# A hybrid attention trunk in f32 on one core: compressed-key scores taken from the selected-branch products, their mask added by VectorE

**Profile.** One profiled execution on the slowest core, in us unless ns is written; L12 is line 12 of the kernel. 1 busy time (PEld: TensorE's weight loads), 2 busy tenths in 40 slices (PEclk: granted clock), 3 DMA queues, 4 the chain that ended last, 5 costly groups with the idle time before them and its releaser, 6 DMA issues.

```text
span 1765.6 us, 23121 instructions
## 1 busy us (share of the span) xinstructions
PE 1720.5 (97%) x9214; PEld 1386.6 (79%) x9214; DVE 663.0 (38%) x1408; ACT 717.4 (41%) x1361; POOL 807.9 (46%) x495
## 2 busy tenths in 40 slices
PE   7999999999999999999999999999999999999998
PEld 6888766788688888888878887768877888888886
DVE  2454565251443223321243446651522632233113
ACT  5425666362453222232353357662623622222222
POOL 5356555354143444445524566463541344443552
PEclk9999998999999999999999999999999999999999
DMA  5224111133122222232322230011421222232221
GB/s 192 96 88 133 48 26 25 61 128 123 36 96 72 96 95 96 84 107 95 121 96 95 89 133 27 24 49 60 156 95 37 72 96 95 96 100 92 95 97 70
DMA packets 100758, 154.15 MB, mean 87 GB/s; under 512 B 4348, under 2 KB 76332, under 8 KB 100652
## 3 DMA queue, kind: packets, MB, share of 16 engines
q1 hardware_dynamic: 97532, 147.15, 25.1%
q10 hardware_dynamic: 3120, 5.52, 1.0%
HBM read 150.56 MB, written 2.10 MB: 86 GB/s over the span
## 4 chain that ended last, share of the span: by engine, by line
PE 90%; DVE 4%; POOL 3%; ACT 2%; issue 1%; DMA 0%; POOLq 0%; SPq 0%; ACTq 0%; DVEq 0%
PE banks L1484 25%; PE banks L1486 24%; PE banks L1485 24%; PE banks L1771 4%; PE banks L1749 4%; PE banks L1728 4%; POOL w_lo L721 2%; PE banks L1901 1%; PE banks L1883 1%; PE banks L1721 1%; ACT w_hi L814 1%; PE banks L1514 1%; DVE banks L1174 1%; DVE h L1175 0%; ACT rows L779 0%
## 5 line engine op out<-in xcount | busy, mean ns | idle before, releaser
L721 POOL TENSOR_TENSOR w_lo<-raw,w_hi 128x1024 fp32r<-128x1024 f32 (+2 forms) x264 | 633.9, 2422 | 762.5 <-ACT w_hi L814 762.5
L814 ACT ACTIVATE w_hi<-raw 128x1024 fp32r<-128x1024 f32 (+2 forms) x264 | 259.4, 1026 | 735.2 <-PE banks L1486 721.6
L1484 PE MATMUL banks<-w_hi,a_lo 128*128 128x512 f32 (+1 forms) x864 | 333.5, 386 | 5.8 <-POOL w_lo L721 5.7
L1485 PE MATMUL banks<-w_lo,a_hi 128*128 128x512 f32 (+1 forms) x864 | 330.1, 382 | 0.0
L1486 PE MATMUL banks<-w_hi,a_hi 128*128 128x512 f32 (+1 forms) x864 | 330.1, 382 | 0.0
L1484 PE MATMUL banks<-a_hi,w_lo 128*128 128x512 f32 x768 | 299.6, 390 | 0.0
L1486 PE MATMUL banks<-a_hi,w_hi 128*128 128x512 f32 x768 | 298.8, 389 | 0.0
L1485 PE MATMUL banks<-a_lo,w_hi 128*128 128x512 f32 x768 | 298.8, 389 | 0.0
L1484 PEld LDWEIGHTS banks<-w_hi,a_lo 128*128 128x128 f32 x864 | 162.2, 188 | 42.0 <-POOL w_lo L721 9.2
L1486 PEld LDWEIGHTS banks<-w_hi,a_hi 128*128 128x128 f32 x864 | 162.2, 188 | 31.5
L1485 PEld LDWEIGHTS banks<-w_lo,a_hi 128*128 128x128 f32 x864 | 162.3, 188 | 30.8 <-issue 0.5
(11 more groups left out here) (229 smaller groups left out, 2368.7 us busy)
## 6 DMA issues: line engine op xcount, KB each, us to landing
raw<-in_ffn_w_up SPq DMA_DIRECT2D x44, 1024.0 KB, 5.0
raw<-in_w_in SPq DMA_DIRECT2D x20, 1024.0 KB, 4.9
raw<-in_ffn_w_down SPq DMA_DIRECT2D x20, 1024.0 KB, 4.9
raw<-in_x_wk SPq DMA_DIRECT2D x8, 1024.0 KB, 5.1
raw<-in_x_wv SPq DMA_DIRECT2D x8, 1024.0 KB, 4.9
raw<-in_x_wq SPq DMA_DIRECT2D x8, 1024.0 KB, 5.0
raw<-in_x_wo SPq DMA_DIRECT2D x8, 1024.0 KB, 4.9
raw<-in_cmp_wk SPq DMA_DIRECT2D x4, 1024.0 KB, 5.3
```

The source lines that it names most:

```text
L721: inc(pool.tensor_tensor(lo_half(u, half), raw_half(u, half), hi_half(u, half).bitcast(F32), ALU.subtract), lo_made)
L814: inc(act.activation(hi_half(u, half), raw_half(u, half), ACT.Copy), hi_made)
L1484: pe.matmul(dst, st_lo, mv_hi, start=first, stop=False)
L1485: pe.matmul(dst, st_hi, mv_lo, start=False, stop=False)
```

**Old kernel.**

| | before |
|---|---|
| time, median of 3 (lowest to highest) | 1764.77 us (1764.69 to 1767.69) |
| the profiled execution: its time, its span | 1767.37 us, 1765.6 us |
| PE busy | 1720.5 us (97%) |
| DVE / ACT / POOL busy | 663.0 / 717.4 / 807.9 us |
| chain that ended last | PE 90%, DVE 4%, POOL 3%, ACT 2%, issue 1% |
| granted TensorE clock, mean | 0.989 |

**Reference program.**

```python
NSA_CMP_LEN, NSA_CMP_STRIDE = 32, 16        # 31 compressed keys for 512 tokens
s_c = jnp.einsum('bgrqd,bgnd->bgrqn', qg, kc) * scale
p_c = masked_softmax(s_c, cmp_end[None, :] <= qpos[:, None])
o_c = jnp.einsum('bgrqn,bgnd->bgrqd', p_c.astype(vc.dtype), vc)
...
s_s = jnp.einsum('bgrqd,bgqnld->bgrqnl', qg, k_sel).reshape(B, G, R, Q_BLOCK, topn * SL) * scale
p_s = masked_softmax(s_s, m_s).reshape(B, G, R, Q_BLOCK, topn, SL)
o_s = jnp.einsum('bgrqnl,bgqnld->bgrqd', p_s.astype(vs.dtype), v_sel)
...
o = gc[..., 0:1] * o_c + gc[..., 1:2] * o_s + gc[..., 2:3] * o_w
```

**Modification.** The compressed keys are stored in front of the selected-branch keys in one tile, `nsa_kT`: 32 columns of compressed keys, then 512 of selected keys, then 512 of window keys. The sel items t = 0, 1 and 2 multiply against 32 more columns, so the compressed scores of their queries come out in front of their own scores in the same product. Item t = 3 already fills its bank with 512 columns; its compressed scores come from one more product per half, made in item t = 2. VectorE adds the mask to the compressed scores and writes them into SBUF (one instruction in each of the items t = 0, 1, 2, ahead of the row maxima), and the cmp item reads them from there. The cmp item has no TensorE scores any more; its transposes and value products stay. The identity-and-mask product is gone, and PSUM bank pairs alternate over the items with scores only.

```diff
...
+SCORED = [i for i in range(NI) if KIND[i] != "cmp"]
...
+
+
+def scored(i):
+
+    return i - upto(("cmp",), i)
+
+
+def beside(i):
+
+    return KIND[i] == "sel" and ITEMS[i][1] < T - 1
+
+
+def key_at(i):
+
+    return (2 * CMPP if ITEMS[i][1] == T - 2 else CMPP) if beside(i) else 0
...
-        X = region(2 * KD * S * 4)
+        X = region(2 * KD * S * 4 + CMPP * 4)
...
-        kT = view("kT", [P, 6, S], F32, X + KD * S * 4)
-        cprobT = view("cprobT", [P, 2, 2, P], F32, X + (KD + 6) * S * 4)
...
+        kT = view("kT", [P, 4, S], F32, X + KD * S * 4)
+        nsa_kT = view("nsa_kT", [P, CMPP + 2 * S], F32, X + (KD + 4) * S * 4)
+        cprobT = view("cprobT", [P, 2, 2, P], F32, X + (KD + 6) * S * 4 + CMPP * 4)
...
-        ident_r = new("ident_r", [P, P], F32R)
         causal = new("causal", [P, S + 8])
-        cmp_mask = new("cmp_mask", [P, T, CMPP], F32R)
+        cmp_mask = new("cmp_mask", [P, T, CMPP])
...
-        kcT = new("kcT", [P, CMPP])
...
+        qk = signal("qk", scored(NI))
         n_half = per_half(NI, 0) - 1
+        cmp_kept = signal("cmp_kept", 4 * (T - 1))
...
-        def s_bank(i, hp, n):
-            return bank(2 * (i % 2) + hp, n)
+        def s_bank(i, hp, n, at=0):
+            return bank(2 * (scored(i) % 2) + hp, n, at)
+
+        def keys(row, n, extra=0):
+
+            if row < 4:
+                return kT[:, row, 0:n]
+            at = CMPP + S * (row - 4)
+            return nsa_kT[:, at - extra:at + n]
+
+        def cmp_scores(m):
+
+            return proj[:, m % 2, NKC:NKC + 2 * T * CMPP].rearrange("p (h t j) -> p h t j", h=2, j=CMPP)
...
-            return (qT if kind == "q" else kT)[:, row, :], HD ** -0.5 if kind == "q" else 1.0
+            return (qT[:, row, :], HD ** -0.5) if kind == "q" else (keys(row, S), 1.0)
...
-            pool.memset(kcT[:], 0.0).then_inc(pro_pool, 1)
...
-            pool.tensor_copy(ident_r[:], ident[:]).then_inc(pro_pool, 1)
...
-                            inc(act.activation(probs(i, hp), s_bank(i, hp, item_keys(i)), ACT.Exp, scale=-1.0,
+                            inc(act.activation(probs(i, hp), s_bank(i, hp, item_keys(i), key_at(i)), ACT.Exp, scale=-1.0,
...
+                            dve.memset(nsa_kT[:, NCMP:CMPP], 0.0)
+                            inc(dve.tensor_copy(nsa_kT[:, 0:NCMP], bank(7, NCMP, 384)), kcT_ready)
...
                 def row_max(i):
-                    dve.wait_ge(qk.sem, qk.at(l, i + 1))
                     n = item_keys(i)
+                    g, t = ITEMS[i]
                     if KIND[i] == "cmp":
                         wait_slot(dve, l, i)
-                        src = s_bank(i, 0, 1024).rearrange("p (h x) -> p h x", h=2)[:, :, 0:P].rearrange("p h (t j) -> p h t j", j=CMPP)
+                        dve.wait_ge(cmp_kept.sem, cmp_kept.at(l, (T - 1) * upto(("cmp",), i + 1)))
+                        src = cmp_scores(GROUPS[g][0])
                         link(dve.tensor_reduce(c_max[:], src, AX.X, ALU.max))
                         inc(dve.tensor_tensor(cprobs(i), src, c_max[:].unsqueeze(3).broadcast_to([P, 2, T, CMPP]), ALU.subtract), maxed)
-                    elif KIND[i] == "sb":
+                        return
+                    dve.wait_ge(qk.sem, qk.at(l, scored(i) + 1))
+                    if beside(i):
+                        k = 2 if t == T - 2 else 1
+                        src = s_bank(i, 0, 1024).rearrange("p (h x) -> p h x", h=2)[:, :, 0:k * CMPP].rearrange("p h (t j) -> p h t j", j=CMPP)
+                        mask = cmp_mask[:, t:t + k, :][:, ::-1, :].unsqueeze(1).broadcast_to([P, 2, k, CMPP])
+                        inc(dve.tensor_tensor(cmp_scores(GROUPS[g][0])[:, :, t:t + k, :][:, :, ::-1, :], src, mask, ALU.add), cmp_kept)
+                    if KIND[i] == "sb":
                         if sb_at(i) > 2:
                             dve.wait_ge(sb_d.sem, sb_d.at(l, sb_at(i) - 2))
                         src = s_bank(i, 0, 1024).rearrange("p (h x) -> p h x", h=2)[:, :, 0:n]
...
                         for hp in range(2):
-                            x = s_bank(i, hp, n)
+                            x = s_bank(i, hp, n, key_at(i))
                             inc(dve.tensor_tensor_reduce(x, x, causal[:, S - n:S], -1.0, 3.0e38, ALU.add, ALU.min,
                                                          stat(neg_max, i, hp)), maxed)
...
-                        wait_bank(pe, l, i - 2)
+                    if scored(i) >= 2:
+
+                        wait_bank(pe, l, SCORED[scored(i) - 2])
...
-                    if kind == "cmp":
-                        if g == GROUPS.index((2, "cmp")):
-                            pe.wait_ge(kcT_ready.sem, kcT_ready.at(l, 1))
-                        for hp in range(2):
-                            pe.matmul(s_bank(i, hp, P), ident_r[:], cmp_mask[:].rearrange("p t j -> p (t j)"),
-                                      start=True, stop=False, skip_group_check=True)
-                            for t in range(T):
-                                ins = pe.matmul(bank(2 * (i % 2) + hp, CMPP, CMPP * t), qT[HD * hp:HD * hp + HD, m, P * t:P * t + P],
-                                                kcT[HD * hp:HD * hp + HD, :], start=False, stop=True, skip_group_check=True)
-                        inc(ins, qk)
-                    else:
-                        row = {"moba": m, "sel": 4, "win": 5, "sb": m - 4}[kind]
+                    if kind == "sel" and t == 0 and g == GROUPS.index((2, "sel")):
+                        pe.wait_ge(kcT_ready.sem, kcT_ready.at(l, 1))
+                    row = {"moba": m, "sel": 4, "win": 5, "sb": m - 4}[kind]
+                    extra = CMPP if beside(i) else 0
+                    for hp in range(2):
+                        half = slice(HD * hp, HD * hp + HD)
+                        ins = pe.matmul(s_bank(i, hp, n + extra, key_at(i) - extra), qT[half, m, P * t:P * t + P], keys(row, n, extra)[half],
+                                        start=True, stop=True)
+                    if key_at(i) > CMPP:
                         for hp in range(2):
                             half = slice(HD * hp, HD * hp + HD)
-                            ins = pe.matmul(s_bank(i, hp, n), qT[half, m, P * t:P * t + P], kT[half, row, 0:n], start=True, stop=True)
-                        inc(ins, qk)
+                            ins = pe.matmul(s_bank(i, hp, CMPP), qT[half, m, P * t + P:P * t + 2 * P], nsa_kT[half, 0:CMPP], start=True, stop=True)
+                    inc(ins, qk)
...
-                    if i < NI:
+                    if i < NI and KIND[i] != "cmp":
                         scores(i)
```

More of the change, by code:

```diff
@@ L220, in build @@
         qT = view("qT", [P, 8, S], F32, X)
-        kT = view("kT", [P, 6, S], F32, X + KD * S * 4)
-        cprobT = view("cprobT", [P, 2, 2, P], F32, X + (KD + 6) * S * 4)
-        vc_tiles = view("vc_tiles", [P, T, 2, HD], F32, X + (KD + 7) * S * 4)
+        kT = view("kT", [P, 4, S], F32, X + KD * S * 4)
+        nsa_kT = view("nsa_kT", [P, CMPP + 2 * S], F32, X + (KD + 4) * S * 4)
+        cprobT = view("cprobT", [P, 2, 2, P], F32, X + (KD + 6) * S * 4 + CMPP * 4)
+        vc_tiles = view("vc_tiles", [P, T, 2, HD], F32, X + (KD + 7) * S * 4 + CMPP * 4)
         Y = region(T * NPROJ * 4)
@@ L372, in build @@
         sb_d = signal("sb_d", n_sb)
-        qk = signal("qk", NI)
+        qk = signal("qk", scored(NI))
         n_half = per_half(NI, 0) - 1
+        cmp_kept = signal("cmp_kept", 4 * (T - 1))
         maxed = signal("maxed", n_half)
@@ L694, in _ @@
             pool.memset(ident[:], 0.0).then_inc(pro_pool, 1)
-            pool.memset(kcT[:], 0.0).then_inc(pro_pool, 1)
-            link(pool.memset(cmp_valid[:], 1.0), 5)
+            link(pool.memset(cmp_valid[:], 1.0), 4)
             pool.affine_select(out=ident[:], in_=ident[:], compare_op=ALU.not_equal, fill=1.0, base=0,
@@ L705, in _ @@
             link(pool.affine_select(out=cmp_valid[:], in_=cmp_valid[:], compare_op=ALU.is_ge, fill=0.0, base=-31,
-                                    pattern=[[P, T]], channel_multiplier=1), 9)
-            pool.tensor_copy(ident_r[:], ident[:]).then_inc(pro_pool, 1)
+                                    pattern=[[P, T]], channel_multiplier=1), 8)
             pool.tensor_copy(causal[:, S - P:S], stage[:, 1, :]).then_inc(pro_pool, 1)
             pool.tensor_copy(cmp_mask[:].rearrange("p t j -> p (t j)"), stage[:, 3, :]).then_inc(pro_pool, 1)
-            pool.wait_ge(pro_pool, 12)
+            pool.wait_ge(pro_pool, 10)
             pool.memset(nt[:, 0:1], 0.0).then_inc(lo_made.sem, 2 * RING)
@@ L1005, in _ @@
                     if i in O_STEPS:
-                        act.wait_ge(qk.sem, qk.at(l, i))
+                        act.wait_ge(qk.sem, qk.at(l, scored(i)))
                         o_parts(O_STEPS[i])
                     if i == NI:
-                        act.wait_ge(qk.sem, qk.at(l, NI))
+                        act.wait_ge(qk.sem, qk.at(l, scored(NI)))
```

(7 more changed lines are left out.)

**Effect.** New time over old: 0.997, so close to no change.

The changed kernel takes 1759.99 us (median of 17; 1758.0 to 1763.99), the kernel before 1764.69 us (median of 17) beside it: a ratio of 0.997, 95% interval 0.9961 to 0.998. That is 4.7 us faster, where 12.4 us were forecast, and above the range of 1748.0 to 1759.0 us. Single executions differ with the granted clock: spans of 1756.3 to 1757.5 us have a clock of 0.993, spans of 1760.5 to 1762.3 us one of 0.989 or 0.990. The profiled execution took 1758.2 us, at 0.993; the one of before took 1767.37 us, at 0.989. So the profiled pair lies 9.1 us apart (in span), more than the medians do.

What follows compares the result with a forecast made beforehand. TensorE was taken to bound the attention steps. From 1764.8 us, 14.9 us net work (20.2 removed, 5.3 added) came off and 2.5 us of new waits went on: 1752.4 us, range 1748.0 to 1759.0 us.

Steps and rivals of the forecast that it cites:

- That TensorE sets the pace in the attention steps: In the attention steps TensorE is busy almost throughout, so its time removed from a compressed item should leave the total.
- The work: 20.2 us removed, 5.3 us added, 14.9 us net: TensorE, 8 pairs of heads: compressed scores of 2.53 us each go; wider and extra products add 0.66 us each.
- the extra pair of 32-column products: Small TensorE products for the last query tile, claimed to cost up to 0.50 us per pair of heads.
- Given back: 2.5 us: New waits around the shortened compressed item, from VectorE's added work and transposes arriving before GpSimd or probability copies finish: 2.5 us.
- The way to slower: SBUF-only subtraction and three additions cost TensorE 1.9 + 1.3 us per pair: 25 us back, about 1775 us; slower 0.04.
- The row that the prediction took as its sign: Profile row read as an SBUF-only addition of 8 columns taking 2.27 us beside GpSimd, cited for a slower subtraction.
- The three mask additions: VectorE's short additions per pair of heads ahead of the row maxima, about 0.3 us each by estimate.

**Why the prediction was wrong: the work went as forecast, and new waits took most of it back.**

The main cause of the outcome: the change took 15 to 17 us of TensorE's work away, and TensorE then waited 14.7 us longer for the copies that VectorE and ScalarE make of transposed probabilities and outputs (19.6 us, 4.9 us before). Two things hold those copies up. One is weight casts and output parts beside the compressed items, which the removed products had covered: 8.4 us of the waits came back with the products cut alone, and with the casts and output parts moved away the changed kernel took 1736.3 us. The other is VectorE's subtraction of the compressed maxima, which now has two SBUF operands and is held by GpSimd (up to 2.31 us, not 0.42 us; with a one-operand instruction in its place the kernel took 1750.4 us, with GpSimd's weight subtractions moved away 1749.9 us). Work less waits would have left about 2 us in the profiled pair of executions; about 7 us of half clock went as well, which makes their 9.1 us. The medians are 4.7 us apart, as the profiled execution of before was 2.7 us over its median and the one of after 1.8 us under its own.

- **That TensorE sets the pace in the attention steps, so its work leaves the total.** This held only for the kernel as it stood. Its compressed products filled 2.53 us just where ScalarE, VectorE and GpSimd had to catch up. With those products replaced in the kernel before by one product of 128 columns for each half, and nothing else touched, the waits grew by 8.4 us without any change to VectorE's work. So part of the give-back belongs to the removal itself.
- **The work: 20.2 us removed, 5.3 us added, 14.9 us net.** Right, and a little small: the span less waits and clock falls by 16.8 us (1743.0 to 1726.2), and by 14.9 us between the two kernels with the casts moved. One term was too large: the extra pair of 32-column products costs 0.24 us, not 0.50 us.
- **Given back: 2.5 us.** This is the step that failed, by 12 us: 14.7 us came back. The prediction gave 0.3 us to each pair of heads, without following what each engine had to do between the last selected item and the second window item; the runs showed 1.8 us over each of the 8 pairs on average, from the two causes above.
- **The way to slower that was given little: the subtraction reads SBUF alone and may be held beside GpSimd.** This was the mechanism, in part, but not at the price put on it, 1.9 us in each of 8 pairs. Its eight instances took 424 ns each before, when no GpSimd instruction ran beside them. After, two ran beside none (0.42 and 0.43 us), four took 0.81 us and two 2.31 us beside a weight subtraction of 2.35 us, 5.3 us more in all. Both halves of the change are needed: with the products cut but the operand left in PSUM, the subtraction ran beside GpSimd's weight subtraction too and took 0.42 us. With a reduction of one SBUF operand in its place it took 420 ns each time and the kernel took 1750.4 us; with GpSimd's weight subtractions moved to other steps it took 1749.9 us. That is about 10 us under the changed kernel, either way. The row that the prediction took as its sign, 2.27 us for 8 columns, is a multiplication by the gates and not an addition; it had two SBUF operands all the same. The argument against it, that VectorE was idle for much of these steps, failed because an average of idle time does not help a copy that stands in order behind the held instruction. The Trainium skill has the rule in SBUF — State Buffer, section "Who interferes with whom": two SBUF inputs contend with a GpSimd instruction that reads SBUF, and a reduction doesn't; both halves are seen here beside the same weight subtraction, in the 2.31 us of the subtraction and the 0.42 us of the reduction in its place.
- **The three mask additions, priced at 0.3 us each in the give-back and at 1.3 us together in the way to slower.** They took 0.19 to 0.29 us each and cost nothing that shows: without all but one of them in each layer the kernel took 1758.3 us, and the waits for VectorE's copies were 10.9 us, not 11.1.
- **What the sum left out: the clock.** Before, it stood at 0.50 for 3 to 10 us in each of the 8 pairs, beginning 2.0 to 2.6 us after the 32-column products began, 17.1 us lost in the profiled execution (one minus the clock, times the length); the mean over the span, 0.989, doesn't show where. After, it fell in five places, each at a wait of TensorE, with 10.2 us lost. The two sorts can be told apart: with the casts and output parts moved away from the compressed items, the kernel before stayed at 1763.6 us and 17.1 us lost, while the changed kernel came to 1736.3 us with nothing lost. So the change was worth 27.3 us on that schedule, and 4.7 us on its own.

What stays open: what in the compressed products brings the clock down while the records show TensorE as busy, and why it falls in some pairs and not in others of the same kernel (with the casts moved, the kernel before lost it in five of eight pairs and kept it in three). The 10 us that the held subtraction costs divide only roughly: with the one-operand instruction the waits fell by 5.0 us and the clock's share by 1.7 us in the profiled executions, with GpSimd's part moved by 6.3 and 0 us. Nor do the runs part the weight casts from the output parts, which were moved together.

**What to carry to other kernels.**

When work is taken from the engine that sets the pace, list what every other engine does in order in those same microseconds, and look for casts and copies that the removed work had covered: here 8.4 us of waits came with the cut of about 15 us alone, and 14.7 us with the whole change; moving casts and output parts to other steps (worth 0.9 us in the kernel before) then gave 24 us. When an operand moves from PSUM to SBUF, look whether the instruction now has two SBUF operands and what GpSimd will run beside it once the steps are shorter: in the kernel before, nothing did. Read the granted clock by stretches of a few microseconds, not as a mean of the span: here 15 us of work, mostly of very small products, was worth 27.3 us once the waits were out of the way, because the half clock went with it.

**What the hardware showed that was not expected.**

- The granted clock fell to 0.50 while the records showed TensorE busy all the time: from 216 to 219 us before, 3.00 of 3.00 us busy, just behind eight products of 32 columns. The Trainium skill, TensorE: Matmul & The Clock Gate, section "What's actually happening", has the clock follow how busy the array has been. The stretches behind waits agree (TensorE busy for 0.44 of 3.00 us, then the clock at 0.50); for those before the change, the busy share of the records doesn't show it.
- Two 32-column products on different halves of the partitions, one behind the other, took 0.24 us; four on the same half took 1.00 us (213.47 to 214.47 before), 0.25 us each. In turn over the halves, one cost half as much here. The two cases differ in one thing more, which no run parts from it: the four accumulate onto a mask already in the bank.
